# Half-array score matmuls in pairs, gate weights split in the last expert, and earlier loads around the experts

### What is the reference?

```python
s = einsum('bqhcd,bkhcd->bhcqk', q_i, k)          # c = 0, 1; d = 64
s = s - slopes * abs(qpos - kpos)
pr = softmax(s)
a = pr[:, :, 0] - lam * pr[:, :, 1]
o = einsum('bhqk,bkhe->bqhe', a, v)
...
g, idx = top_k(softmax(x @ w_router).T, cap)       # cap = 256 tokens per expert
xs = x[idx]
hid = silu(xs @ w_gate[e]) * (xs @ w_up[e])
y = (hid @ w_down[e]) * g                          # added back to the rows idx of h
...
h = h + sigmoid(rmsnorm(h, g_ple) @ w_ple_gate) * (p @ w_ple_proj)
out = rmsnorm(h, g_final)
```

### What was edited?

In differential attention the query and the key tile hold both maps once, map 0 in rows 0 to 63 and map 1 in rows 64 to 127. A score bank is made of three matmuls over 64 rows (high by high, high by low, low by high), and the matmuls of the two maps alternate, so that neighbours use different row halves and different banks. The scores of two key groups are issued one after the other, at every second group. A head has one key split instead of two, and its loads of queries and keys bring each value once. The gather of the first expert's rows and the loads of its first three weight chunks are issued in the routing stage, into buffers that both stages share. The gate weight of the last stage is loaded and split during the last expert, with the gain of the norm folded in, and the last expert's last product is finished by halves, scaled on VectorE and ScalarE. The last stage loads its tiles four ahead, without a hardware loop, and makes the norm of a tile two steps ahead of its products.

```diff
@@ -845,13 +845,13 @@
     PCH = CH - 1
     with Parts(nc, "df") as m:
         ident = m.sb("ident", [P, P])
-        q_raw = [m.sb(f"q_raw{b}", [P, 2, P]) for b in range(2)]
+        q_raw = [m.sb(f"q_raw{b}", [P, P]) for b in range(2)]
         k_st = m.sb("k_st", [P, SEQ])
-        k_hi = [m.sb(f"k_hi{i}", [P, 2, SEQ], F32R) for i in range(2)]
-        k_lo = [m.sb(f"k_lo{i}", [P, 2, SEQ], F32R) for i in range(2)]
+        k_hi = [m.sb(f"k_hi{i}", [P, SEQ], F32R) for i in range(2)]
+        k_lo = [m.sb(f"k_lo{i}", [P, SEQ], F32R) for i in range(2)]
         v_sb = [m.sb(f"v_sb{i}", [P, TILES, P]) for i in range(2)]
-        q_high = [m.sb(f"q_high{b}", [P, 2, P]) for b in range(2)]
-        q_parts = [m.sb(f"q_parts{b}", [P, 2, P], F32R) for b in range(2)]
+        q_hi = [m.sb(f"q_hi{b}", [P, P], F32R) for b in range(2)]
+        q_lo = [m.sb(f"q_lo{b}", [P, P], F32R) for b in range(2)]
         bias = [m.sb(f"bias{b}", [P, SEQ]) for b in range(2)]
...
                 if not isinstance(m, int) or m >= 2:
                     pool.wait_ge(s_ready, m * 8 - 8)
-                pool.tensor_tensor(q_parts[b][:, :, :], q_raw[b][:, :, :], q_high[b][:, :, :],
+                pool.tensor_tensor(q_lo[b][:, :], q_raw[b][:, :], q_hi[b][:, :].bitcast(F32),
                                    ALU.subtract).then_inc(q_ready, 1)
...
+            def split_k(h):
+                act.wait_ge(k_loaded, 16 * (h + 1))
+                act.activation(k_hi[h % 2][:, :], k_st[:, :], ACT.Copy, scale=EXP_SCALE).then_inc(k_hi_ready, 1)
...
             def scores(n, b, h, g):
-                for c in range(2):
-                    u = n * 8 + (2 * g + c)
-                    if g == 0 and c == 0:
-                        pe.wait_ge(q_ready, n + 1)
-                        pe.wait_ge(k_lo_ready, 2 * h + 2)
-                    if not isinstance(n, int) or u >= 4:
-                        pe.wait_ge(biased, u - 3)
-                    rows = slice(g * BANK, (g + 1) * BANK)
-                    pe.matmul(s_ps[:, 2 * (g % 2) + c, :], q_parts[b][:, c, :], k_hi[h % 2][:, c, rows],
-                              start=True, stop=False)
-                    pe.matmul(s_ps[:, 2 * (g % 2) + c, :], q_parts[b][:, c, :], k_lo[h % 2][:, c, rows],
-                              start=False, stop=True).then_inc(s_ready, 1)
+
+                if g == 0:
+                    pe.wait_ge(q_ready, n + 1)
+                    pe.wait_ge(k_lo_ready, h + 1)
+                u = n * 8 + 2 * g
+                if not isinstance(n, int) or u >= 4:
+                    pe.wait_ge(biased, u - 2)
+                keys = slice(g * BANK, (g + 1) * BANK)
+                for of_q, of_k in ((q_hi, k_hi), (q_hi, k_lo), (q_lo, k_hi)):
+                    for c in range(2):
+                        rows = slice(c * DH, (c + 1) * DH)
+                        mm = pe.matmul(s_ps[:, 2 * (g % 2) + c, :], of_q[b][rows, :], of_k[h % 2][rows, keys],
+                                       start=(of_k is k_hi and of_q is q_hi), stop=(of_q is q_lo))
+                        if of_q is q_lo:
+                            mm.then_inc(s_ready, 1)
 
             def turn(n, b, g):
 
@@ -1225,8 +1203,9 @@
 
             def step(n, b, h, i):
                 for g in range(CH):
-                    if has(n, i, 0):
+                    if has(n, i, 0) and g % 2 == 0:
                         scores(n, b, h, g)
+                        scores(n, b, h, g + 1)
                     if has(n, i, 2):
...
+def gather_rows(pool, first, slot_token, hn_moe, e, ticks):
+
+    pool.tensor_copy(first.tokens[:, :], slot_token[:, :, bass.ds(e, 1)].rearrange("p a e -> p (a e)")
+                     ).then_inc(first.tokens_ready, 1)
+    pool.wait_ge(first.tokens_ready, e + 1)
+    pool.sem_inc(ticks, 1)
+    for a in range(CAP // P):
+        pool.indirect_dma_start(out=first.rows[:, a, :], out_offset=None, in_=hn_moe,
+                                in_offset=bass.IndirectOffsetOnAxis(ap=first.tokens[:, a:a + 1], axis=0)
+                                ).then_inc(first.gathered, 16)
+
...
+            for c in range(EXP_RING):
+                sp.dma_start(wide(first.w_st[c]), gate_up_chunk(w_gate, w_up, 0, c)).then_inc(first.w_loaded[c], 16)
             for n in range(TILES):
...
             low(TILES - 1)
+            pool.wait_ge(tokens_made, 1)
+            gather_rows(pool, first, slot_token, hn_moe, 0, ticks)
+            pool.wait_ge(first.gathered, 32)
...
             def expert(e):
                 for c in range(PER):
                     r = c % RING
-                    first = isinstance(e, int) and e == 0 and c < RING
-                    if not first:
-                        sp.wait_ge(wlo_ready, e * PER + (c - RING + 1))
...
+                        continue
...
                             bass.ds(e, 1), :, FB * q:FB * (q + 1), :].rearrange("e p k c -> (e p) k c")
                         dst = tall(w_st[r])
                     sp.dma_start(dst, src).then_inc(w_loaded[r], 16)
-
+                    if is_last(e) and c < KB:
+                        if c >= 2:
+                            sp.wait_ge(pwlo_ready, c - 1)
+                        sp.dma_start(pw_st[c % 2][:, :], w_ple_gate[0, c * P:(c + 1) * P, :]).then_inc(pw_loaded[c % 2], 16)
...
+            def split_pw(k):
+                if k == 0:
+                    act.wait_ge(pgain_in, 16)
+                act.wait_ge(pw_loaded[k % 2], 16 * (k // 2 + 1))
+                act.activation(pw[0][:, k, :], pw_st[k % 2][:, :], ACT.Copy, scale=pgain[:, k:k + 1]).then_inc(pwhi_ready, 1)
...
+                        if is_last(e):
+                            split_pw(c)
...
+            act.wait_ge(y_half, 2)
+            act.wait_ge(y_free, E)
+            act.activation(y[:, 1, :], y_ps[:, 1, :], ACT.Copy, scale=slot_gate[:, 1, E - 1:E]).then_inc(y_half_scaled, 1)
...
+            def split_pw(k):
+                if k == 0:
+                    dve.wait_ge(pgain_in, 16)
+                dve.wait_ge(pwhi_ready, k + 1)
+                dve.scalar_tensor_tensor(out=pw[1][:, k, :], in0=pw_st[k % 2][:, :], scalar=pgain[:, k:k + 1],
+                                         in1=pw[0][:, k, :].bitcast(F32), op0=ALU.mult, op1=ALU.subtract).then_inc(pwlo_ready, 1)
...
             all_experts(dve, expert)
-            scale_y(E - 1)
+            dve.wait_ge(y_half, 1)
+            dve.wait_ge(y_free, E)
+            dve.tensor_scalar(y[:, 0, :], y_ps[:, 0, :], slot_gate[:, 0, E - 1:E], None, ALU.mult).then_inc(y_scaled, 1)
 
...
+                def product(f, a):
+                    slots = slice(f * CAP + a * P, f * CAP + (a + 1) * P)
+                    for n in range(D // BANK):
+                        cols = slice(n * BANK, (n + 1) * BANK)
+                        dst = y_ps[:, a, cols]
+                        start, stop = q == 0 and f == 0, q == NC - 1 and f == FB - 1
+                        pe.matmul(dst, hid_hi[:, q, slots], hi[:, f, cols], start=start, stop=False)
+                        pe.matmul(dst, hid_hi[:, q, slots], lo[:, f, cols], start=False, stop=False)
+                        mm = pe.matmul(dst, hid_lo[:, q, slots], hi[:, f, cols], start=False, stop=stop)
+                    return mm
+
+                if is_last(e) and q == NC - 1:
+                    for a in range(HALVES):
+                        for f in range(FB):
+                            mm = product(f, a)
+                        mm.then_inc(y_half, 1)
+                    return
...
+            def load_h(n):
+                sp.dma_start(h_in[n % HB][:, :], h_res[n * P:(n + 1) * P, :]).then_inc(h_loaded[n % HB], 16)
+
+            def load_p(n):
+                sp.dma_start(p_in[n % HB][:, :], pp[n * P:(n + 1) * P, :]).then_inc(p_loaded[n % HB], 16)
+
+            for n in range(HB - 1):
+                load_h(n)
+            load_p(0)
+            sp.dma_start(g_out[:, :], g_final.rearrange("(l n) -> l n", l=1).partition_broadcast(P).rearrange("p l n -> p (l n)")
+                         ).then_inc(gain_loaded, 16)
+            load_h(HB - 1)
+            for n in range(1, HB):
+                load_p(n)
+            for n in range(TILES):
+                sp.wait_ge(out_ready, n + 1)
+                sp.dma_start(out[0, n * P:(n + 1) * P, :], out_sb[n % 2][:, :]).then_inc(out_stored[n % 2], 16)
+                if n + HB < TILES:
+                    load_h(n + HB)
+                    load_p(n + HB)
             for b in range(2):
                 sp.wait_ge(out_stored[b], 8 * TILES)
...
+            square(0)
+            high(0)
+            square(1)
+            for n in range(TILES):
+                if n + 1 < TILES:
+                    high(n + 1)
+                if n + 2 < TILES:
+                    square(n + 2)
+                finish(n)
...
+            def turn(n):
+                pe.wait_ge(normed, n + 1)
+                for g in range(NG):
+                    if n >= 1:
```

(142 more changed lines are left out.)

305 lines of the change are left out of this document (102 added, 203 removed).

### Where does the old version spend its time?

The page is one execution under the profiler, slowest core; times in us unless marked ns, Lnnn a source line. Parts: engine busy times, 40 slices in busy tenths (PEclk is TensorE's granted clock), DMA queues, the critical chain, the costliest instruction groups (busy, mean ns, idle before and its releaser), DMA issues. The chain is left out here.

```text
span 3407.5 us, 55949 instructions
## 1 busy us (share of the span) xinstructions
PE 3078.2 (90%) x19125; PEld 2705.3 (79%) x19125; DVE 1663.5 (49%) x3015; ACT 1376.0 (40%) x1945; POOL 948.0 (28%) x1024
## 2 busy tenths in 40 slices
PE   7999997799689999995998679999999999997787
PEld 5888886688578888884777579899998999996576
DVE  5111110566477676774443745555555555553444
ACT  4000000577477667773222334434344343432332
POOL 1311100455277777773211400011000110000000
PEclk9999999899799999997999889999999999998899
DMA  4222212434344453442333356667666676664432
GB/s 145 81 71 75 74 59 64 135 112 128 103 144 149 137 162 124 135 142 104 134 120 110 106 186 198 216 203 222 208 197 209 200 225 203 202 204 118 148 111 93
DMA packets 305457, 490.61 MB, mean 144 GB/s; under 512 B 40894, under 2 KB 235454, under 8 KB 294590
## 3 DMA queue, kind: packets, MB, share of 16 engines
q1 hardware_dynamic: 286910, 451.34, 40.1%
q0 software_dynamic: 9216, 33.56, 4.2%
q10 hardware_dynamic: 9216, 4.20, 0.4%
HBM read 395.00 MB, written 94.04 MB: 144 GB/s over the span
## 5 line engine op out<-in xcount | busy, mean ns | idle before, releaser
L2106 DVE TENSOR_TENSOR ex_w_lo<-ex_w_st,ex_w_hi 128x2048 fp32r<-128x2048 f32 x192 | 440.2, 2293 | 360.7 <-ACT ex_w_hi L2053 360.7
L2196 PE MATMUL ex_gu_ps<-ex_xt_hi,ex_w_hi 128*128 128x256 f32 x2048 | 575.1, 281 | 13.4 <-PE ex_y_ps L2218 11.1
L2198 PE MATMUL ex_gu_ps<-ex_xt_hi,ex_w_lo 128*128 128x256 f32 x2048 | 572.0, 279 | 0.0
L2197 PE MATMUL ex_gu_ps<-ex_xt_lo,ex_w_hi 128*128 128x256 f32 x2048 | 571.7, 279 | 0.0
L2053 ACT ACTIVATE ex_w_hi<-ex_w_st 128x2048 fp32r<-128x2048 f32 x192 | 367.0, 1912 | 330.7 <-PE ex_y_ps L2218 175.7
L2196 PEld LDWEIGHTS ex_gu_ps<-ex_xt_hi,ex_w_hi 128*128 128x128 f32 x2048 | 385.1, 188 | 20.0 <-issue 20.0
L2198 PEld LDWEIGHTS ex_gu_ps<-ex_xt_hi,ex_w_lo 128*128 128x128 f32 x2048 | 385.7, 188 | 0.0
L2197 PEld LDWEIGHTS ex_gu_ps<-ex_xt_lo,ex_w_hi 128*128 128x128 f32 x2048 | 384.0, 188 | 0.0
L362 PE MATMUL pr_out<-pr_h_hi,pr_w_all 128*128 128x512 f32 x1024 | 324.3, 396 | 14.4 <-DVE pr_h_lo L291 8.5
L1141 DVE CUSTOM_DVE_ANT_0 df_probs<-df_s_ps,df_bias,df_nmax 128x512 f32<-128x512 f32 x384 | 272.7, 747 | 131.7 <-PE df_s_ps L1195 78.0
L2037 POOL DMA_INDIRECT h_res<-ex_y,ex_tokens_out x32 | 50.9, 1591 | 992.5 <-DVE ex_y L2132 987.6
(11 more groups left out here) (258 smaller groups left out, 6087.5 us busy)
## 6 DMA issues: line engine op xcount, KB each, us to landing
df_bias<-alibi SPq DMA_DIRECT2D x64, 1024.0 KB, 5.5
ex_w_st<-in_w_gate SPq DMA_DIRECT2D x64, 1024.0 KB, 5.1
ex_w_st<-in_w_up SPq DMA_DIRECT2D x64, 1024.0 KB, 5.2
ex_w_st<-in_w_down SPq DMA_DIRECT2D x64, 1024.0 KB, 4.9
feat_t<-pr_stage SPq DMA_DIRECT2D x64, 256.0 KB, 2.4
pr_wst<-in_w_in SPq DMA_DIRECT2D x12, 1024.0 KB, 6.0
pr_xt<-in_x SPq DMA_DIRECT2D x16, 512.0 KB, 3.9
v_tok<-pr_stage SPq DMA_DIRECT2D x32, 256.0 KB, 2.0
```

What stands on the lines that cost most here:

```text
L2106: dve.tensor_tensor(w_lo[r][:, :], w_st[r][:, :], w_hi[r][:, :].bitcast(F32), ALU.subtract).then_inc(wlo_ready, 1)
L2196: pe.matmul(dst, hi[:, k, cols], xt_hi[:, k, :], start=(k == 0), stop=False)
L2197: pe.matmul(dst, hi[:, k, cols], xt_lo[:, k, :], start=False, stop=False)
L2198: mm = pe.matmul(dst, lo[:, k, cols], xt_hi[:, k, :], start=False, stop=(k == KB - 1))
```

### What were the times without the change?

| what | before |
|---|---|
| median of three runs | 3401.84 us |
| the profiled execution's own time | 3409.17 us |
| its span in the profile | 3407.5 us |
| TensorE busy | 3078.2 us, 90% of the span |
| VectorE busy | 1663.5 us, 49% |
| ScalarE busy | 1376.0 us, 40% |
| GpSimd busy | 948.0 us, 28% |
| mean granted TensorE clock | 0.952 of full speed |

### What did the forecast say?

The prediction took steady differential attention to be bound by TensorE, busy 100 of 100 us. Its terms, 48 + 5 + 11 + 12 + 22 - 2 = 96 us saved, gave 3306 us, range 3275 to 3345.

### Did it help?

The edit saved 3.0% of the run time.

The changed kernel takes 3299.65 us, median of four runs (3299.28 to 3305.64), against 3402.48 us for the kernel before, median of four runs on the same chip (3400.95 to 3408.17). The ratio is 0.9699, with a 95% interval from 0.9682 to 0.9716: 103 us or 3.0% faster. The profiled execution took 3305.64 us, its span is 3303.7 us. TensorE's busy time fell only from 3078.2 to 3051.9 us, and its granted clock went from 0.952 to 0.960.

What follows compares the result with a forecast made beforehand.

Steps and rivals of the forecast that it cites:

- the pairs: Differential attention scores: half-array matmuls run two at once, three passes instead of four; 64 us at most, about 48 expected.
- the switching between half and full array and the margin to GpSimd: Differential attention: array switches twice per query block and narrower GpSimd margin, lowering the gain from 64 us to about 48.
- half the key and query traffic and fewer splits: Differential attention: half the query and key traffic and two fewer key splits per head may give another 5 us.
- Moving the first gather and weight loads ahead of the experts: Between routing and experts: first rows' gather and first three weight chunks move ahead of the barrier, about 11 us gained.
- From the last expert to the first gate product: Start of the last stage: with weights already split, the first product starts about 12 us earlier.
- The tiles of the last stage: Last stage's 16 tiles, 222 us: loads four tiles ahead should return some 22 of 24 us between tiles.
- the sum of 194: Last stage: 16 tiles, each 48 matmuls at about 0.23 us and eight transposes, 12.1 us, so 194 us.
- The extra splits in the last expert: Last expert: the extra splits made there should cost 2 us.
- The way to the other side: Differential attention: paired half-array matmuls do not overlap, 128 us more against about 48 gained elsewhere, 3482 us; slower had 0.11.

### Why the forecast total held, and which of its steps did not

The forecast was 3306 us with a range from 3275 to 3345; the kernel took 3299.65 us, 103 us less than before. The total held by luck: two errors of about 40 us cancelled, one for the half-array pairs and one for the lighter traffic.

**The main cause of the gain** is that data which was loaded or split late no longer holds the engines up, in two places of about 45 us each, and not that TensorE had fewer passes. In differential attention, each head brought its keys and queries twice and split the keys in two goes; around a head's start the queries came up to 7.9 us late (28.3 us in 5 waits). With only the second map's keys of three heads left out of the kernel before, both their load and their split, the same number of matmuls took 31.6 us less and the kernel 28.6 us less; which of load and split weighs more stays open. With the light traffic but four full-array matmuls per key group, the stage took 578.9 us against 618.2 before and 572.7 changed. In the last stage, TensorE idled while the gate weight was loaded and split, and the tiles were held up while ScalarE waited for its input (76.4 us in 13 waits); the stretch from the last expert's last product to the last gate product fell from 266.9 to 221.5 us.

**Step that failed: the pairs were to bring 48 us** of the 64 that a quarter fewer passes give. They brought 6 to 8, hardly more than the scatter: with four full-array matmuls per key group in their place, one group at a time, the kernel took 3307.7 us. The overlap itself is real (six half-array matmuls in 0.88 us against 1.01 for four full ones), but a steady query block went only from about 9.05 to 8.99 us. With three full-array matmuls per group, which is the same number of passes without any change of array shape (one product and the queries' low part left out), a block took 8.4 us and the kernel 3267.0 us. What failed is the price put on the losses: 16 us for the switching between half and full array and the margin to GpSimd together. They were about 58 us. By the starts of the matmuls in a steady block, an estimate, switching to the half array and back twice takes 0.74 us, 47 us over 64 blocks. Another 0.17 us, 11 us in all, go to a wait that the sum did not have: with the scores of two groups issued together, TensorE waits for VectorE to free a score bank (weight loads idle for 20.9 us in 59 places, 0.8 us in 3 before). GpSimd cost next to nothing: the weight loads of the changed kernel's transposes waited for it for 0.9 us in all. The Trainium skill, page "TensorEngine Tiling (Array Packing)", section "Key Properties", says that changing the tiling mode drains TensorE; the trace fits that, as the weight loader stood idle for 42.7 us in 118 places ahead of the transposes, at most 0.4 us each, with nothing to wait for that the profile shows, and for 0.2 us in all with three full-array matmuls.

**Step that was mis-sized: half the key and query traffic and fewer splits were to give 5 us.** They gave about 39 us between the first and the last score and 6.5 us ahead of the first one (with the light traffic and four full-array matmuls per group, 6.8). The profile of before had shown it: blocks of 16.5 us at a head's start in a stage whose steady block takes 9.05, and ScalarE waiting 28 us for queries. I read the steady stretch, saw TensorE at 100%, and took it for the whole stage; yet 64 blocks of 9.05 us are 579 us, and the stage took 618.

**Moving the first gather and weight loads ahead of the experts, 11 us forecast:** 8.7 us (125.0 to 116.3 us from the routing softmax to the first transposes). No run put this part back alone.

**From the last expert to the first gate product, 12 us forecast:** 17.6 us. With the weight's load and split put back into the last stage, 12.7 of them came back, and the kernel took 3310.7 us. The other 4.9 us were not tried apart; the finish of the last expert by halves lies in them.

**The tiles of the last stage, 22 us forecast:** 27.8 us. They now run at 193.2 us, very near the sum of 194 for products and transposes alone. With the loads one tile later the kernel took 3320.5 us and the tiles 212.2 us, so the fourth tile of lead carries 19 of the 27.8 us. The other 8.8 were not tried apart.

**The extra splits in the last expert, 2 us forecast as a loss:** 1.0 us more in all experts together, no more than scatter.

**The way to the other side** was that half-array matmuls would not overlap, with 3482 us. They overlap: six take 0.88 us, and 0.89 even when the three of one half stand ahead of the three of the other.

### What carries over to other kernels?

A stage's steady pace times its number of steps should be compared with its length before anything is priced: here the 39 us between the two, not the saturated engine, was what could be had cheaply. Half-array matmuls in pairs are worth what they save less the cost of each change to the full array and back, here an estimated 0.37 us; so they should pay where many follow each other, which no run here tried. Work issued in larger lots also wants its buffers free at once, as the wait for score banks shows. A prefetch must be early for the first engine that touches the data in its own program order, which can be a whole step ahead of the engine that seems to need it.

### What did the runs show of the hardware that was not expected?

- Matmuls on the two row halves ran side by side when three for rows 0 to 63 stood ahead of three for rows 64 to 127 in the program: six in 0.89 us, as in the alternating order. The Trainium skill, page "TensorE: Matmul & The Clock Gate", section "The mechanism", says that matmuls start and end strictly in program order; this trace differs, as the first matmul of each half starts at 1403.4 (each half has only one of high by high, and the two stand three apart in the program), and the measurement decides.
- A change between half-array scores and full-array products costs time on both sides that the profile shows as busy: 2.81 us for the transposes and values of two groups after and before half-array scores, 2.58 us for the same between full-array scores.
- Transposes right behind value products start 0.89 us after the first of these, where scores start 0.81 us after it (1403.95, 1404.84, 1405.28 and 1406.09, with three full-array matmuls per group). So transposes and values of two groups in a row take 2.58 us where two groups apart took 2.48, without any half array.
